# Alternating half-array products in a two-direction scan, and separate step sequences for each layer

## What was changed

The scan's steps are issued for both directions together: `d_S` and `d_ws` do nothing for direction 0 and, when called for direction 1, issue the products of both directions head by head, forward and backward in turn, which lie in opposite halves of the array. In `d_out` the carried-state products go head by head through both halves instead of one half after the other. The last six units of the second block are made in the order 0, 3, 1, 4, 2, 5, which alternates the halves of their scores; `pairs` says which two units share a value product, and `pT_at` and `pT_from` which buffer a unit's transposed probabilities use. Twenty spare products go. `mix_order` and `window_order` each return one sequence per layer; one stretch of the first is shown, with the scan's steps of layer 0.

```diff
-def mix_order():
...
-        ("r", 7), ("d_U", 4), ("d_B", 5), ("r", 8), ("d_U", 5), ("d_uw", 0), ("d_uw", 1), ("d_S", 0, 0),
-        ("d_S", 0, 1), ("d_gl", 1, 0), ("d_gl", 1, 1), ("d_ws", 1, 0), ("d_ws", 1, 1), ("r", 9), ("d_S", 1, 0),
-        ("d_S", 1, 1), ("d_gl", 2, 0), ("d_gl", 2, 1), ("d_ws", 2, 0), ("f", 28, 0), ("d_ws", 2, 1), ("f", 28, 1),
-        ("f", 28, 2), ("d_S", 2, 0), ("d_S", 2, 1), ("f", 28, 3), ("b_hi", 0), ("b_hi", 1), ("b_lo", 0), ("b_hi", 2),
-        ("b_lo", 1), ("d_ws", 3, 0), ("b_lo", 2), ("b_hi", 3), ("d_ws", 3, 1), ("f", 29, 0), ("f", 29, 1),
-        ("b_lo", 3), ("f", 29, 2), ("f", 29, 3), ("f", 30, 0), ("f", 30, 1), ("f", 30, 2), ("f", 30, 3),
...
+def mix_order(l):
...
+        ("d_S", 0, 1), ("f", 26, 3), ("d_gl", 1, 1), ("d_S", 0, 0), ("b_hi", 0), ("b_hi", 1), ("d_gl", 1, 0),
+        ("d_ws", 1, 0), ("b_hi", 2), ("f", 27, 0), ("d_ws", 1, 1), ("f", 27, 1), ("f", 27, 2), ("f", 27, 3), ("f", 28, 0),
+        ("d_S", 1, 1), ("d_S", 1, 0), ("b_lo", 0), ("r", 9), ("d_gl", 2, 0), ("b_lo", 1), ("d_gl", 2, 1), ("f", 28, 1),
+        ("f", 28, 2), ("d_ws", 2, 1), ("f", 28, 3), ("f", 29, 0), ("f", 29, 1), ("b_hi", 3), ("f", 29, 2), ("f", 29, 3),
+        ("f", 30, 0), ("f", 30, 1), ("f", 30, 2), ("f", 30, 3), ("d_ws", 2, 0), ("f", 31, 0), ("d_S", 2, 0), ("d_S", 2, 1),
+        ("f", 31, 1), ("f", 31, 2), ("b_lo", 2), ("d_ws", 3, 1), ("b_lo", 3), ("f", 31, 3), ("f", 32, 0), ("f", 32, 1),
+        ("d_ws", 3, 0), ("f", 32, 2), ("d_out", 0), ("d_out", 1), ("d_hn1",), ("f", 32, 3), ("f", 33, 0), ("f", 33, 1),
+        ("f", 34, 0), ("f", 34, 1), ("f", 35, 0), ("d_hn2",), ("f", 35, 1), ("f", 36, 0), ("f", 36, 1), ("f", 37, 0),
+        ("f", 38, 0),
+    ), (
...
 SPARE = {
     ("turn", "n1"): (0, 2), ("turn", "n2"): (2, 10), ("lin", "a"): (4, 0), ("lin", "b", 0): (3, 3), ("lin", "b", 1): (4, 4),
-    ("lin", "b", 2): (2, 2), ("t_prob", 0): (2, 4), ("t_prob", 2): (1, 4), ("v_val", 0): (0, 4), ("d_S", 1, 0): (2, 3),
-    ("l_cqT",): (7, 7), ("l_mT", 0): (7, 7), ("v_pv", 0): (2, 2), ("v_pv", 2): (1, 1), ("z_route", 1): (1, 1),
+    ("lin", "b", 2): (2, 2), ("l_cqT",): (7, 7), ("l_mT", 0): (7, 7), ("v_pv", 0): (2, 2), ("v_pv", 2): (1, 1), ("z_route", 1): (1, 1),
     ("aff",): (2, 2), ("chosen",): (6, 6), ("Pm0",): (1, 1),
 }
...
-def window_order():
+def window_order(l):
...
-        for h in range(6):
+        for h in (0, 3, 1, 4, 2, 5):
             kv, g = h // 3, h % 3
             pp = slice(64 * kv, 64 * kv + 64)
             units.append(dict(q=cT[pp, g, :], k=cT[pp, 3, :], bias=swa, scale=0.125, sink=[z[:, h:h + 1] for z in sink],
                               v=lambda kt, kv=kv: P2[:, kt, 1696 + 64 * kv:1760 + 64 * kv], o=640 + 64 * h))
         NU = len(units)
+        pairs = [(2 * c, 2 * c + 1) for c in range(5)] + [(10, 12), (14, 11), (13, 15)]
+        chunk = {s: c for c, two in enumerate(pairs) for s in two}
+        pT_at = [s % 4 for s in range(14)] + [2, 0]
+        pT_from = [None] * 4 + list(range(10)) + [10, 12]
...
             def d_ws(l, s, i):
 
-                n, t, pp = scan_at(s, i)
-                e.wait_ge(*V("ST", l, i, s))
-                e.wait_ge(*A("w", l, i, n % 2))
-                k, pb = bank("ws", l, s, i)
+                if i == 0:
+                    return
+                ks = []
+                for i in range(2):
+                    e.wait_ge(*V("ST", l, i, s))
+                    e.wait_ge(*A("w", l, i, scan_at(s, i)[0] % 2))
+                    ks.append(bank("ws", l, s, i))
                 for h in range(4):
-                    m = mm(pb[pp, 128 * h:128 * h + 128], WT[i][:, n % 2, t, h, :], ST[:, i, s - 1, h, :])
-                m.then_inc(*P.up("ws", l, s, i))
-                psum.until(k, V, "ws", l, s, i)
+                    for i, (k, pb) in enumerate(ks):
+                        n, t, pp = scan_at(s, i)
+                        m = mm(pb[pp, 128 * h:128 * h + 128], WT[i][:, n % 2, t, h, :], ST[:, i, s - 1, h, :])
+                        if h == 3:
+                            m.then_inc(*P.up("ws", l, s, i))
+                            psum.until(k, V, "ws", l, s, i)
 
             def d_S(l, s, i):
 
-                n, t, pp = scan_at(s, i)
-                e.wait_ge(*new_values(l, i, n))
-                if s == 0:
-                    e.wait_ge(*A("KD", l, i))
-                k, pb = bank("S", l, s, i)
+                if i == 0:
+                    return
+                ks = []
+                for i in range(2):
+                    e.wait_ge(*new_values(l, i, scan_at(s, i)[0]))
+                    if s == 0:
+                        e.wait_ge(*A("KD", l, i))
+                    ks.append(bank("S", l, s, i))
                 for h in range(4):
-                    m = mm(pb[:, 128 * h:128 * h + 128], KD[i][pp, t, h, :], BU[i][pp, t, h, :])
-                m.then_inc(*P.up("S", l, s, i))
-                psum.until(k, V, "ST", l, i, s + 1)
+                    for i, (k, pb) in enumerate(ks):
+                        n, t, pp = scan_at(s, i)
+                        m = mm(pb[:, 128 * h:128 * h + 128], KD[i][pp, t, h, :], BU[i][pp, t, h, :])
+                        if h == 3:
+                            m.then_inc(*P.up("S", l, s, i))
+                            psum.until(k, V, "ST", l, i, s + 1)
 
...
                     k, pb = bank("oc", l, t, i)
                     for h2 in carried(t, i):
                         n = 2 * t + h2
-                        s = n if i == 0 else 3 - n
-                        pp = slice(64 * h2, 64 * h2 + 64)
-                        e.wait_ge(*V("ST", l, i, s))
-                        for h in range(4):
-                            m = mm(pb[pp, 128 * h:128 * h + 128], kqT[:, h, 256 + 128 * t + 64 * h2:256 + 128 * t + 64 * h2 + 64],
-                                   ST[:, i, s - 1, h, :])
+                        e.wait_ge(*V("ST", l, i, n if i == 0 else 3 - n))
+                    for h in range(4):
+                        for h2 in carried(t, i):
+                            n = 2 * t + h2
+                            s = n if i == 0 else 3 - n
+                            m = mm(pb[64 * h2:64 * h2 + 64, 128 * h:128 * h + 128],
+                                   kqT[:, h, 256 + 128 * t + 64 * h2:256 + 128 * t + 64 * h2 + 64], ST[:, i, s - 1, h, :])
                     m.then_inc(*P.up("oc", l, t, i))
...
-                e.wait_ge(*A("pT2", l, 2 * c + 1))
+                e.wait_ge(*A("pT2", l, max(pairs[c])))
                 k, pb = bank("pv2", l, c)
                 for kt in range(2):
                     for j, pp in enumerate(halves):
-                        m = mm(pb[pp, 0:256], units[2 * c + j]["v"](kt), v4(pT2[(2 * c + j) % 4], 2)[:, :, 128 * kt:128 * kt + 128],
+                        s = pairs[c][j]
+                        m = mm(pb[pp, 0:256], units[s]["v"](kt), v4(pT2[pT_at[s]], 2)[:, :, 128 * kt:128 * kt + 128],
                                kt == 0, kt == 1)
                 m.then_inc(*P.up("pv2", l, c))
...
                     e.wait_ge(*(P("ada_col", l, 2) if f0 == 0 else P("ws", l, 3, 1) if f0 == 6 else P("w", l, 1)))
+                    if f0 == 6:
+                        e.wait_ge(*P("ws", l, 3, 0))
...
             def c_copy(l, s):
                 if s > 3:
-                    e.wait_ge(*P("pv2", l, (s - 4) // 2))
+                    e.wait_ge(*P("pv2", l, chunk[pT_from[s]]))
                 e.wait_ge(*P("pT2", l, s))
-                copy(pT2[s % 4], ps("pT2", l, s)[:, :]).then_inc(*A.up("pT2", l, s))
+                copy(pT2[pT_at[s]], ps("pT2", l, s)[:, :]).then_inc(*A.up("pT2", l, s))
 
```

More of the change, by code:

```diff
@@ L166, in until @@
         self.held[k], self.free[k] = False, (by, what, key)
-def mix_order():
[L172 to L187, removed]
[5 rows of a table removed]
-        ("f", 27, 3), ("d_X",), ("d_B", 1), ("d_U", 1), ("d_B", 2), ("d_U", 2), ("d_B", 3), ("d_U", 3), ("d_B", 4),
-        ("r", 7), ("d_U", 4), ("d_B", 5), ("r", 8), ("d_U", 5), ("d_uw", 0), ("d_uw", 1), ("d_S", 0, 0),
-        ("d_S", 0, 1), ("d_gl", 1, 0), ("d_gl", 1, 1), ("d_ws", 1, 0), ("d_ws", 1, 1), ("r", 9), ("d_S", 1, 0),
-        ("d_S", 1, 1), ("d_gl", 2, 0), ("d_gl", 2, 1), ("d_ws", 2, 0), ("f", 28, 0), ("d_ws", 2, 1), ("f", 28, 1),
-        ("f", 28, 2), ("d_S", 2, 0), ("d_S", 2, 1), ("f", 28, 3), ("b_hi", 0), ("b_hi", 1), ("b_lo", 0), ("b_hi", 2),
-        ("b_lo", 1), ("d_ws", 3, 0), ("b_lo", 2), ("b_hi", 3), ("d_ws", 3, 1), ("f", 29, 0), ("f", 29, 1),
[4 rows of a table removed]
-    )
@@ new lines, in mix_order @@
+def mix_order(l):
+    return ((
+        ("a_prep",), ("f", 0, 0), ("f", 0, 1), ("a_scale",), ("a_rope", 0), ("f", 1, 0), ("f", 1, 1), ("f", 2, 0),
+        ("f", 2, 1), ("f", 3, 0), ("f", 3, 1), ("a_rope", 1), ("f", 4, 0), ("f", 4, 1), ("f", 5, 0), ("a_rope", 2),
+        ("a_rope", 3), ("a_sum",), ("d_conv", 0), ("d_conv", 1), ("d_conv", 2), ("d_conv", 3), ("f", 5, 1), ("f", 6, 0),
```

(102 more changed lines are left out.)

## The program it belongs to

```python
def gated_delta_rule_chunked(q, k, v, g, beta):
    ...
    def step(state, inp):
        qd_i, kd_i, u_i, w_i, qk_i, gl_i = inp
        v_new = u_i - jnp.einsum('bhcd,bhde->bhce', w_i, state)
        o_i = jnp.einsum('bhcd,bhde->bhce', qd_i, state) + jnp.einsum('bhcm,bhme->bhce', qk_i, v_new)
        state = state * gl_i[..., None, None] + jnp.einsum('bhcd,bhce->bhde', kd_i, v_new)
        return state, o_i
    ...

def gated_deltanet(q, k, v, z, b, a, conv_w, A_log, dt_bias, out_gain):
    ...
    o_fwd = gated_delta_rule_chunked(q, k, v, g[0], beta[0])
    o_bwd = jnp.flip(gated_delta_rule_chunked(jnp.flip(q, 2), jnp.flip(k, 2), jnp.flip(v, 2),
                                              jnp.flip(g[1], 2), jnp.flip(beta[1], 2)), 2)
    o = (o_fwd + o_bwd).transpose(0, 2, 1, 3)
    ...

def window_gqa(q, k, v, sink, cos, sin):
    ...
    s = jnp.einsum('bnqkgd,bnjkd->bnkgqj', qb, kb).astype(jnp.float32) * (HEAD_DIM ** -0.5)
    ...
    p = jax.nn.softmax(jnp.concatenate([s, sink_logit], axis=-1), axis=-1)[..., :-1].astype(v.dtype)
    o = jnp.einsum('bnkgqj,bnjkd->bnqkgd', p, vb)
    return o.reshape(B, S, SWA_HEADS * HEAD_DIM)
```

## Baseline

| | |
|---|---|
| time before, median of 3 | 2264.05 us (2259.43 to 2269.36) |
| profiled execution, its time as the span from first to last instruction | 2264.9 us |
| mean granted clock of TensorE | 0.930 |
| TensorE busy (matmul) | 1930.7 us, 85% of the span |
| VectorE busy | 908.8 us, 40% |
| ScalarE busy | 631.8 us, 28% |
| weight queue q1, share of 16 engines | 68.3% |
| chain that ended last, by engine | PE 60%, DMA 27%, DVE 7%, ACT 3% |

### Profiler output for the unedited kernel

How to read it: one execution, slowest core, us unless ns; L and a number is a source line. 1 busy time by engine, 2 the same in 40 slices (tenths; PEclk the granted TensorE clock), 3 DMA queues, 4 the chain that set the end, 5 groups by cost and what they waited for, 6 DMA issues and landing times.

```text
span 2264.9 us, 31221 instructions
## 1 busy us (share of the span) xinstructions
PE 1930.7 (85%) x12944; PEld 1292.3 (57%) x12944; DVE 908.8 (40%) x1518; ACT 631.8 (28%) x1090; POOL 43.2 (2%) x46
## 2 busy tenths in 40 slices
PE   6999999999999999999999766666798996666666
PEld 3878888987878889987755311211276552122111
DVE  2665575645665576645754100000058520000001
ACT  3243335544243235534451100000044310000001
POOL 0001000000001000000000000000000000000000
PEclk9999999999999999999999988888899998887878
DMA  9554248556523244554438999999972689999997
GB/s 337 227 192 187 77 184 299 187 186 237 208 75 150 85 177 151 185 189 113 175 141 330 429 426 426 428 427 427 425 236 112 273 337 427 428 426 426 428 427 307
DMA packets 117302, 617.50 MB, mean 273 GB/s; under 512 B 18304, under 2 KB 21290, under 8 KB 83370
## 3 DMA queue, kind: packets, MB, share of 16 engines
q1 hardware_dynamic: 116586, 613.85, 68.3%
q10 hardware_dynamic: 576, 1.66, 0.2%
HBM read 614.44 MB, written 1.05 MB: 272 GB/s over the span
## 4 chain that ended last, share of the span: by engine, by line
PE 60%; DMA 27%; DVE 7%; ACT 3%; issue 1%; SPq 0%; POOL 0%; DVEq 0%; ACTq 0%
PE pb L640 58%; DMA ring<-in_w_up_dram 17%; DMA ar<-in_w_up_dram 4%; DMA hT<-in_w_up_dram 4%; PE pb L643 3%; DVE ar L1574 2%; DVE ar L1566 2%; ACT ar L2339 1%; DMA ring<-in_w_down_dram 1%; DVE ar L1578 1%; DMA ring<-in_ada_w_dram 1%; ACT ar L2343 1%; DVE small L1582 1%; DVE ar L1570 0%; ACT hT L2339 0%
## 5 line engine op out<-in xcount | busy, mean ns | idle before, releaser
L640 PE MATMUL pb<-ar 64*64 64x64 f32 (+10 forms) x3760 | 465.2, 379 | 101.0 <-DMA hT<-in_w_up_dram 43.6
L640 PE MATMUL pb<-ring,ar 128*32 128x512 f32 (+1 forms) x2160 | 367.6, 715 | 171.0 <-DMA ring<-in_w_up_dram 126.8
L640 PEld LDWEIGHTS pb<-ar 64*64 64x64 f32 (+5 forms) x3760 | 225.9, 145 | 273.0 <-issue 245.7
L2343 ACT COPY ar<-pb 128x512 f32<-128x512 f32 (+2 forms) x195 | 112.8, 579 | 948.3 <-PE pb L640 877.2
L1578 DVE COPY ar<-pb 128x512 f32<-128x512 f32 (+5 forms) x98 | 58.7, 599 | 760.9 <-PE pb L640 748.5
L640 PEld LDWEIGHTS pb<-ring,ar 128*32 128x32 f32 (+1 forms) x2160 | 98.4, 130 | 378.0 <-issue 368.4
L640 PE MATMUL pb<-hT,ring 128*128 128x256 f32 x1024 | 235.3, 388 | 0.0
L640 PEld LDWEIGHTS pb<-hT,ring 128*128 128x128 f32 x1024 | 196.2, 195 | 29.9 <-issue 3.4
L1566 DVE TENSOR_TENSOR ws<-ring,ws 128x1024 fp32r<-128x1024 f32 x128 | 156.9, 1226 | 123.5 <-ACT ws L2343 122.1
L640 PE MATMUL pb<-hs,ws 128*128 128x256 f32 x1536 | 186.3, 283 | 4.9 <-ACT hs L2343 2.4
L640 PEld LDWEIGHTS pb<-hs,ws 128*128 128x128 f32 x1536 | 184.7, 192 | 7.0 <-issue 2.3
(11 more groups left out here) (162 smaller groups left out, 1658.9 us busy)
## 6 DMA issues: line engine op xcount, KB each, us to landing
ring<-in_w_down_dram SPq DMA_DIRECT2D x48, 2048.0 KB, 28.3
ring<-in_w_gate_dram SPq DMA_DIRECT2D x42, 2048.0 KB, 28.7
ring<-in_w_up_dram SPq DMA_DIRECT2D x42, 2048.0 KB, 23.8
ring<-in_w_mlp_dram SPq DMA_DIRECT2D x32, 2048.0 KB, 7.9
ring<-in_w_in_dram SPq DMA_DIRECT2D x28, 2048.0 KB, 11.3
ring<-in_ada_w_dram SPq DMA_DIRECT2D x24, 2048.0 KB, 8.3
...
```

Of the source, the lines that this page charges most:

```text
L640: return e.matmul(o, l, r, start=start, stop=stop)
L2343: return e.copy(o, i)
```

## Forecast, written ahead of the run

TensorE was taken to bound both layers' scan stages, and weight traffic to set the pace from the experts on. Pairing 8, spare products 3 and sequences 2 sum to 13 us saved: 2251 us, range 2236 to 2268.

## Timing with the edit

New time over old: 0.9857, so faster.

The changed kernel takes 2231.88 us (median of four, 2228.73 to 2233.72) where the kernel before took 2262.1 us beside it: a ratio of 0.9857, 95% interval 0.9843 to 0.9871.

A forecast was written before the change was run, and what follows sets the result against it.

The forecast's parts named there:

- pairing: Scan stages of both layers: alternating array halves at 61 ns a product removes 10 us of matmul time, counted as 8.
- the spare products: Dropping 20 of 110 spare products removes 11 us of matmul time; counted as 3 us because they stood before waits.
- new sequences may give 1 us a layer: New step orders, which no row prices better: 1 us a layer, 2 us in all.
- the condition that gate products fill the waits: Scan of both layers: removed matmul time shortens the run as long as gate matmuls fill waits on VectorE's chain.
- The second block: Window order worth most where DMA queues idle (0.29 busy, 1104 to 1180 us); earlier expert-slot release moves the end.
- strongest way to the other side: Fewer spares, longer waits drop layer 1's clock; later slot releases cost 8 us per window stage: 2270 us; slower, chance 0.13.

## Afterwards

### Why the prediction was wrong: the terms were added up, but the sequence decides what each is worth

The forecast was faster, 2251 us, as a sum of 8 us for pairing, 3 for the spare products and 2 for the sequences. The direction was right; the measured 2231.88 us, 30.2 less than before, is more than twice the sum. That the direction came right owes something to luck: on the old sequence of the first block, pairing and the spare products, 11 of the 13 us, made that block 3.1 us longer together.

**The step that failed is the last term, "new sequences may give 1 us a layer".** The sequences are the main cause of the outcome. With the spare products in place and the scan's products unpaired, they took the kernel from 2265.3 to 2243.04 us, 0.9903 of before: two thirds of the gain of the whole change (0.97 of 1.43%; the second block's new order of units was in place). With the old first-block sequence put back under everything else, the kernel took 2257.28 us, which is 25.4 of the 30.2 us lost again.

**What they do is fill TensorE's waits, and its clock falls less often.** The first block's gain lies in layer 1's mix stage, the stretch from a layer's first gate or projection product to its first branch product. The new sequences, without pairing and with the spare products, took it from 216.9 to 203.9 us. Before, TensorE was busy 212.99 of 218 us of a window around it, with them 204.00 of 204: 5.0 us of waits are gone, of which 4.1 lay in the attention steps, the longest 2.05 us on VectorE, and 0.9 in the scan. The rest of the 13.0 us is that the same products took less time, with a granted clock of 0.99 instead of 0.97.

In the scan the sequence decides what removed work is worth. Before, the scan of layer 1 had 4 or 8 gate records between two steps, and the rest lay ahead of the scan or behind it; the new sequence puts 16 or 20, 3.7 to 4.6 us, between the steps, and TensorE no longer waits for VectorE's update of the state. With the old sequence under the paired products and without the twenty spare products it waited 7.0 us in the scan, 3.06 of them at once.

With the whole change the idle time of the stage fell from 5.0 to 1.1 us, and the granted clock rose from 0.97 to 1.00. The stage is 21.4 us shorter, and the busy times of its groups say where: 7.2 us of spare products; 5.7 of the scan's records that use half of the array (16.3 us before, 13.9 with the new sequences alone, 10.6 with the pairing); 3.9 of waits; and 4.4 because the same gate products and transposes took 119.2 and 12.1 us, and take 115.8 and 11.1 now. The prediction had seen the stretch from 220 to 295 us of layer 0, busy 73.99 of 75 us, and taken it for the limit of both layers' scan, on the condition that gate products fill the waits. On the old sequence the condition did not hold: part of that busy time stood in front of waits.

The granted clock has two levels, full and half (2.4 and 1.2 GHz). Before, it was 0.62 from 585 to 588 us, at the start of layer 1's mix stage; 0.72 from 674 to 680, after a wait of 2.05 us on VectorE, and from 686 to 692, after the gate sums; and 0.84 and 0.82 from 766 to 776, where the scan waited. After, the whole stage shows 1.00, the same gate sums included. By these rows (an estimate: each stretch times what its clock lacks to 1.00) the stage lost 6.2 us to the clock before and nothing after; with the new sequences alone it lost 1.7 (0.68 from 587 to 590, 0.82 from 590 to 594). So about 4.5 of their 13.0 us are the clock, 5.0 the waits, and 3 to 4 were not traced.

**Terms that were taken as independent are not.** Pairing was expected to give 8 us. The prediction put a paired record at 61 ns, as in products that already alternated, 0.98 us for 16. The records shrank in kind, if not in size: 1.71 to 1.16 us and 1.58 to 1.09 us, and the carried outputs from 2.08 to 1.96 us. The Trainium skill, on the page "TensorEngine Tiling (Array Packing)", section "Theoretical Speedup", allows up to twice the rate where a dimension is at most 64; this trace shows 1.47 and 1.45 times. On the new sequence undoing the pairing costs 5.9 us. On the old sequence, pairing and removed spare products together made the first block's two mix stages 3.1 us longer: layer 1's idle time rose from 5.0 to 14.5 us and layer 0's from 5.5 to 11.4, which took the whole gain.

**The spare products** were put at 3 us, since they stood in front of waits. On the old sequence they were worth nothing: taking them out of the kernel before gave 1.0011 of its time, since in layer 1 4.1 of their 6.7 us became idle time and in layer 0 the clock fell to 0.57 in two stretches, 12 us long together, in which it had been 1.00. On the new one putting them back costs 6.1 us, because TensorE is then busy 201 of 201 us of layer 1's stage. One price was given to a term that has two.

**The second block** was named as the place where a new sequence would pay, but was given 1 us a layer. Its two attention stages went from 95.9 and 94.2 to 91.2 us each, 7.7 in all, and the old sequence there costs 8.0 us (95.2 us each). Against before, TensorE's idle time in these stages fell by 1.5 us only (16.0 to 14.5). What fell more is the time of the score products that use half of the array: at a clock of 1.00, 40 records took 11.0 us before, 10.2 with the new order of units on the old sequence and 7.3 after, because the new sequence puts units of opposite halves next to each other. How much the sequence gives there with the old order of units was not tried. The weight traffic behind did not take the gain back: the stretches between the attention stages and to the end kept their length within 1 us.

**Layer 0 of the first block gained little**, 4.1 us, and none of it by the sequence alone (217.1 against 216.3 us). Its waits on VectorE fell from 3.3 to 2.8 us, and stalls on no semaphore rose from 1.7 to 3.7 us; the section on the hardware shows them.

The prediction's strongest way to the other side, a lower clock in layer 1 and later releases of the experts' buffers, did not come about: the mean granted clock is 0.931 against 0.930 before, and the attention stages became shorter. On the old sequence fewer spare products did bring lower clocks, but in layer 0.
